# ScalarE's last GELU of an item behind the second square of the next item's queries

### Which function is being tuned?

```python
q = rms_norm(q.reshape(B, T, N_Q_HEADS, HEAD_DIM), lp['q_norm'])   # per-head norm
...
a = swa_prompt(q, k, v, lp['sinks'])                               # 64-query blocks, window 128
...
x = x + mix
# conv_ffn(rms_norm(x, norm_ffn)):
h = xn @ w_up                                                      # (B, T, 2*2816)
hc = conv_b + sum_j conv_w[j] * h_ext[:, j:j + T]                  # causal, width 3
gate, val = jnp.split(hc, 2, axis=-1)
y = (jax.nn.gelu(gate, approximate=False) * val) @ w_down
x = x + y
```

### What was edited?

In the queries of an item that follows another, ScalarE's program had: square 0, GELU 21 of the item before, load of the Ln table, square 1, Ln and Exp of chunk 0, square 2, and so on. It now has: square 0, square 1, GELU 21, table load, Ln and Exp of chunk 0, square 2, and so on. No other engine's program is changed.

```diff
-            def square(key, N):
+            def square(key, N, last=None):
                 ps, _ = ready("pj", *key)
                 act.activation(out=sq[nsq[0] % 2][:, 0:N], in_=ps[:, 0:N], func=ACTF.Square).then_inc(C["sq"].sem, C["sq"].step(*key))
+                if last:
+                    gelu(last, 21)
+                    preload(ACTF.Ln)
                 headnorm()
                 pend.append((key, N, nsq[0] % 2))
                 nsq[0] += 1
...
                 i, N = it["i"], it["N"]
                 for j in range(4):
-                    square(("q", i, j), N)
-                    if j == 0 and before is not None:
-                        gelu(before, 21)
-                        preload(ACTF.Ln)
+                    square(("q", i, j), N, before if j == 1 else None)
                 headnorm()
```

### What did one profiled run look like?

How to read it: one execution, slowest core, us unless ns; L and a number is a source line. 1 busy time by engine, 2 the same in 40 slices (tenths; PEclk the granted TensorE clock), 3 DMA queues, 4 the chain that set the end, 5 groups by cost and what they waited for, 6 DMA issues and landing times.

```text
span 3357.5 us, 59338 instructions; the slowest of 8 cores (3341.6 to 3357.5 us)
## 1 busy us (share of the span) xinstructions
PE 3264.9 (97%) x17029; PEld 1583.7 (47%) x17029; DVE 2079.0 (62%) x3147; ACT 1746.2 (52%) x3733; POOL 1198.1 (36%) x1923
## 2 busy tenths in 40 slices
PE   5998999999999999999999999999999999999999
PEld 2443444444444444455557544444444444444555
DVE  4563846658474665847576575575847557484746
ACT  5453645546364554646455555454645545463634
POOL 2351614326151442625244242242505234241503
PEclk8999999999999999999999999999999999999999
DMA  9999987766687686779767645445454544546564
GB/s 188 182 181 225 213 198 243 193 216 170 195 231 202 193 195 199 172 236 225 245 194 271 215 158 162 177 139 195 141 198 158 167 173 142 192 144 204 190 221 142
DMA packets 124089, 644.92 MB, mean 192 GB/s; under 512 B 21088, under 2 KB 29952, under 8 KB 68672
## 3 DMA queue, kind: packets, MB, share of 16 engines
q1 hardware_dynamic: 109296, 555.83, 50.7%
q0 software_dynamic: 14480, 85.31, 16.3%
HBM read 661.92 MB, written 91.94 MB: 225 GB/s over the span
## 4 chain that ended last, share of the span: by engine, by line
PE 88%; DMA 5%; issue 2%; ACT 2%; DVE 2%; POOL 1%; SPq 0%; ACTq 0%; DVEq 0%; POOLq 0%
PE psb L532 34%; PE psb L557 18%; PE psb L491 12%; PE psb L500 6%; PE psb L514 6%; PE psb L362 3%; PE psb L378 3%; DMA wslot<-wun 2%; PE psb L467 2%; DMA wslot<-wsc 1%; PE psb L447 1%; PE psb L371 1%; DMA wsc<-wslot 1%; DMA xmid<-xb 1%; PE psb L354 1%
## 5 line engine op out<-in xcount | busy, mean ns | idle before, releaser
L532 PE MATMUL psb<-xn,wslot 128*128 128x512 bf16 (+3 forms) x6336 | 1259.0, 361 | 10.0 <-DMA wslot<-wun 5.7
L532 PEld LDWEIGHTS psb<-xn,wslot 128*128 128x128 bf16 x6336 | 618.9, 98 | 643.7 <-issue 18.9
L782 ACT ACTIVATE ub<-psb,pv 128x512 f32<-128x512 f32 (+3 forms) x792 | 580.3, 741 | 362.5 <-PE psb L532 357.8
L557 PE MATMUL psb<-actT,wslot 128*128 128x512 bf16 (+3 forms) x3168 | 652.3, 362 | 2.7 <-POOL actT L1226 2.2
L996 DVE SCALAR_TENSOR_TENSOR ub<-psb,pv,ub 128x511 f32<-128x511 f32 (+3 forms) x792 | 552.8, 698 | 130.3 <-ACT histp L785 120.8
L999 DVE SCALAR_TENSOR_TENSOR ub<-psb,pv,ub 128x510 f32<-128x510 f32 (+3 forms) x792 | 556.5, 703 | 85.3 <-DVE ub L996 3.7
L491 PE MATMUL psb<-xn,wslot 128*128 128x512 bf16 (+3 forms) x2304 | 503.7, 361 | 6.3 <-DMA wslot<-wun 5.1
L1226 POOL TENSOR_TENSOR actT<-ub 128x512 bf16<-128x512 f32 (+3 forms) x396 | 465.6, 1178 | 2.8 <-POOL ub L1208 2.8
L557 PEld LDWEIGHTS psb<-actT,wslot 128*128 128x128 bf16 x3168 | 302.6, 98 | 341.4 <-issue 51.8
L753 ACT ACTIVATE sgb<-psb,pv 128x512 f32<-128x512 f32 (+3 forms) x288 | 186.2, 649 | 518.9 <-PE psb L491 501.4
L971 DVE TENSOR_TENSOR sgb<-psb,sgb 128x512 f32<-128x512 f32 (+3 forms) x288 | 185.3, 645 | 369.2 <-PE psb L500 263.0
(11 more groups left out here) (112 smaller groups left out, 2652.2 us busy)
## 6 DMA issues: line engine op xcount, KB each, us to landing
wslot<-wsc SPq DMA_DIRECT2D x336, 1024.0 KB, 6.9
wslot<-wsc SPq DMA_DIRECT2D x127, 704.0 KB, 4.9
wslot<-wun POOLq DMA_DIRECT2D x40, 1024.0 KB, 18.5
wsc<-wslot SPq DMA_DIRECT2D x21, 1024.0 KB, 14.2
wsc<-wun POOLq DMA_DIRECT2D x76, 256.0 KB, 6.1
xb<-xT SPq DMA_DIRECT2D x12, 1024.0 KB, 6.8
xmid<-xb SPq DMA_DIRECT2D x48, 256.0 KB, 7.9
xb<-xmid SPq DMA_DIRECT2D x12, 1024.0 KB, 6.0
```

The costliest lines, as they stand in the source:

```text
L532: return pe.matmul(out=psb[b][:, 0:N], lhsT=wu[:, k, lo:lo + 128], rhs=xn2[:, k, 0:N], start=(k == 0), stop=(k == 7))
L557: ins = pe.matmul(out=psb[b][:, 0:N], lhsT=wd[:, k, :], rhs=actT[:, k, 0:N], start=(k == 0), stop=(k == 21))
L782: act.activation(out=ub[j % 4][:, half, 0:N], in_=ps[:, 0:N], func=ACTF.Identity, bias=pvc(l, OFF_CB + c, 1), scale=pvc(l, OFF_CW[2] + c, ...
```

### What were the times without the change?

| what | value |
|---|---|
| time, median of 3 runs | 3359.97 us (3359.65 to 3438.46) |
| time of the profiled execution | 3359.08 us |
| its span, slowest core | 3357.5 us |
| TensorE (PE) busy | 3264.9 us, 97% |
| ScalarE (ACT) busy | 1746.2 us, 52% |
| VectorE (DVE) busy | 2079.0 us, 62% |
| GpSimd (POOL) busy | 1198.1 us, 36% |
| share of PE in the chain that ended last | 88% |
| mean granted TensorE clock, slowest core | 0.989 |

### Did it help?

The edit hardly moved the run time (+0.50%).

| | before | after |
|---|---|---|
| median time | 3359.81 us | 3376.12 us |
| ratio to before (95% interval) | 1 | 1.0050 (1.0038 to 1.0062) |
| span of the profiled execution, slowest core | 3357.5 us | 3374.7 us |
| TensorE busy | 3264.9 us | 3264.6 us |
| ScalarE busy | 1746.2 us | 1747.4 us |

The kernel became slower by 0.5%, 16 to 17 us. No engine has more work: TensorE's busy time is the same to 0.3 us, so the time is idle time of TensorE.

A forecast was written before the change was run, and what follows sets the result against it. TensorE, 97% busy, was taken to bound the kernel, so only its waits among the query projections could change. 15 us for 512-column items and about 1 us for short ones gave 3360 + 16 = 3376, taken as 3375 us (3363 to 3383).

The forecast's parts named there:

- The size of one step: Query projections at 512 columns: Ln, Exp, queries and third head norm come 1.72 - 0.48 = 1.24 us later, TensorE idling.
- The count: Transitions to 512-column items: twelve of the 17 moved GELUs are ahead of one, 12 x 1.24 = 15 us.
- The short items: At 384 columns the second head norm's 0.93 us wait goes, the third waits longer; about 1 us lost for five items.
- The sum: Whole kernel: 3360 + 16 = 3376 us, taken as 3375, since waits for weights may take a little back.
- The late product: Down-projection: last GELU's product needed only by the last of the first 22 matmuls, over 4 us later; delay hidden.
- The strongest way to the other side: Bank release does not bind, or later weight waits swallow 1.24 us; only the 0.93 us waits disappear; about 3356 us.

### Why was the prediction right?

**The cause.** The forecast was 3375 us (3363 to 3383), the measurement 3376.12. The change moved a GELU and a table load of ScalarE behind the second of four squares. Ahead of most 512-column items this put the first Ln 1.24 us later. Ln and Exp are followed by VectorE's write of the first queries, which frees the PSUM bank that the third head-norm matmul takes, and TensorE, 97% busy, stood idle for that: its waits for this write grew from 3.1 to 25.9 us. Three extra Squares put ahead of that Ln, with nothing moved, cost 13 us by themselves (ratio 1.0040). Taking both waits away (another bank for the matmul, and the third square ahead of the Ln), with the GELU as late as in the change, brought the kernel to 3345.32 us, 0.3% faster than the kernel before, which was timed beside it at 3356.01.

**The size of one step.** It was forecast as the projection's 1.72 us, for which the GELU now waits, less the 0.48 us of the second square, which no longer stands between table load and Ln. The trace has 3.02 us before and 4.26 after from the first square to the Ln: 1.24 us, and the same at the matmul that waits. The rows from which the forecast took the 1.72 us are those of the third projection and not of the second; it made no difference, since each projection is the same eight matmuls (the second square follows the first by 1.73 us after the change). The delay came through undiminished because TensorE was ready 0.17 us before that matmul already; the chain had no slack.

**The count.** Twelve transitions of 512 columns were to lose 1.24 us each, 15 us. Eleven did, 13.6 us together. The twelfth, behind the 274-column item, got 0.5 us shorter (11.61 to 11.11). There the GELU waits for its input from GpSimd until 1.7 us behind the first square, before and after alike, so it was not delayed at all, and the second square was taken out of the way. The forecast did not look for this.

**The short items.** They were forecast to trade a wait of 0.93 us on the second square for a longer one on the third head norm, and to lose about 1 us, all five. They lost 1.6 us, and unevenly. The forecast took off a gap of 0.54 us in which the GELU had waited anyway. The two items of 384 columns that follow a 512-column item have no such gap, and lost 1.0 and 0.9 us. Of the two that follow a 384-column item, one has that gap and lost 0.3; the other has a gap of 1.04 us and gained 0.4. The item of 274 columns gained 0.3. With the GELU moved in the short items alone the kernel took 3359.31 us, ratio 1.0008 (0.9995 to 1.0021): too little to time, and no gain. In all 17 transitions the stretch changed as the first Ln had moved, to within 0.2 us: from -0.5 to +1.25 us for the Ln, from -0.5 to +1.3 us for the stretch.

**The sum, and some luck.** The forecast added 15 and 1 us to 16. The transitions gave 13.1 and 1.6 us, 14.7. What brought the total back to 16 or 17 us was not in the forecast. With the longer waits, TensorE's granted clock fell to its lower level behind some of the short transitions, and the down-projection there ran slower: by 1.6 us in the mean of the eight profiled cores, and by 2.9 us between the slowest core before and the slowest after. The means of the eight spans differ by 16.4 us, and the means of the transitions by 14.9. So the mechanism and the size of a step were right, and the total agrees to 1 us because one term was 2 us too large and one was missing. The executions of the kernel before on which the ratio rests took 3355.67 to 3359.97 us, so agreement to 1 us says little in any case.

**The late product.** The forecast held that the last GELU's product is wanted 4 us later and costs nothing. After the change it is finished at 2847.92 us, 2.8 us before the first down-projection matmul of that transition and over 7 us before the one that reads it, and no down-projection matmul behind a moved GELU waits for it.

**The strongest way to the other side.** It said that the bank's release might not bind, or that later waits for weights would swallow the delay. With the third head norm put in another bank the kernel took 3365.31 us (ratio 1.0027 instead of 1.0050), and that matmul started while the queries were still being written, 0.48 us earlier, so the release did bind. And no later wait gave the time back: the mean span grew by more than the transitions did.

**The table load.** The Trainium skill, ScalarE: Activation LUTs, section "What ACT_TABLE_LOAD costs", gives about 1283 ns for the load and about 1380 ns of drain with it. The trace agrees on the load (1.28 us) and shows no drain of that length here: the next activation starts 1.29 us after the load does (2846.47 to 2847.76), and so it is at each of the 71 loads of the profiled core. By the page's total the move would not have come out otherwise, since the load is in the chain before and after.

### What carries over to other kernels?

When work in an in-order engine is moved behind an instruction that waits for another engine, everything behind it is delayed by that wait, and what counts is the difference between the wait taken on and the work that was overtaken: here 1.72 - 0.48 us. That has to be worked out for each kind of item: where the moved instruction was waiting for its own input anyway, only the rest of the wait is taken on, and the move can even gain (one 512-column item got 0.5 us shorter). To see whether it costs time, follow the delayed result to the buffer or bank that it frees, and compare its release with the moment at which the bound engine wants it; with slack of zero the whole delay arrives. Freeing that dependence (another bank, and the next square ahead of the Ln) was worth more here than placing the odd instruction well: it made the kernel 0.3% faster than before even with the late GELU.

### What did the runs show of the hardware that was not expected?

TensorE's granted clock fell behind the idle stretch in the transition to the 274-column item. Windows of the kernel after (stretch: length, busy us and counts of TensorE, weight loads, VectorE, ScalarE and GpSimd, granted clock, share of DMA, GB/s):

```profile
1741.80:1746.00 4.20, 1.49 (x11) 0.81 (x9) 1.19 (x3) 3.99 (x9) 2.10 (x3) 0.88 0.66 198
1746.00:1748.00 2.00, 2.00 (x7) 1.04 (x8) 1.28 (x4) 0.96 (x3) 0.00 (x0) 0.50 0.25 96
1748.00:1750.00 2.00, 2.00 (x8) 0.91 (x7) 1.52 (x8) 0.00 (x0) 0.00 (x0) 0.50 0.00 0
1750.00:1752.00 2.00, 2.00 (x8) 0.95 (x7) 0.00 (x0) 0.00 (x0) 0.00 (x0) 0.55 0.00 0
1752.00:1754.00 2.00, 2.00 (x15) 1.21 (x14) 0.59 (x2) 0.92 (x2) 0.00 (x0) 1.00 0.14 20
```

TensorE was busy for 1.49 of 4.20 us, and then had the lower level (0.50, 1.2 GHz) for most of 6 us. The 22 matmuls of the down-projection that ran there took 6.57 us, and the next 22 took 3.74:

```profile
1746.00 6.57 PE L557 MATMUL psb<-actT,wslot 128*128 128x384 bf16 x22
...
1752.52 3.74 PE L557 MATMUL psb<-actT,wslot 128*128 128x384 bf16 x22
```

So this transition, which had got 0.28 us shorter up to the first of these matmuls, cost time behind it: the same 22 had taken 5.40 us on the profiled core before the change. The figure differs from core to core. Over all eight cores it was 3.73 to 5.40 us before, 3.74 to 6.57 after (5.07 or more on seven of them), and 3.73 or 3.74 on every core with both waits taken away, where TensorE's idle time in the transition was shorter.

The same happened in a second place, which had been free of it. Behind a transition from a 512-column to a 384-column item the kernel after has on this core:

```profile
1426.97 0.32 PE L354 MATMUL psb<-sq,bones_s 128*128 128x384 bf16 x1 [1.75 <-DVE qT L883]
1427.39 6.59 PE L557 MATMUL psb<-actT,wslot 128*128 128x512 bf16 x22
```

The granted clock was 0.53 and 0.62 in the first 4 us of these 22 matmuls. There are two such transitions. Before the change the 22 matmuls behind them took 4.91 us on all eight cores. After it they still did on three cores, and on the other five one of the two stretches took 6.5 to 6.6 us. It came back when the GELU was moved in the short items alone (on two of the four cores read), and not when three extra Squares made the first Ln late ahead of the 512-column items alone. So the longer single wait in the short items goes with it; which cores it meets, and why, stays open.
